# Exchanging rotation halves by ScalarE copies in a hybrid decoder step

## The edit

The halves of units 0 to 3 are copied by ScalarE, four copies of 32x288 a unit, in the slot behind the unit's evacuation; the transfers stay for the other units. The reciprocals for units 4 and 5 are both taken right behind the evacuation two slots later and before that slot's weight split; before, the one for unit 4 stood at the end of the slot ahead and the one for unit 5 behind the split. Units 4 to 7 use four PSUM banks instead of two.

```diff
+TURNED = [u for u in ROTATED if u < U_KAI]
...
+        turned = sem("turned")
...
+        TURN_INC = P // HALF_HD
...
+        def halves_exchanged(u):
+
+            i = index_among(u, ROTATED)
+            if u in TURNED:
+                return turned, TURN_INC * (i + 1)
+            return swapped[i % 2], SWAP_INC * ((i - len(TURNED)) // 2 + 1)
+
...
         def z_bank(u):
 
-            return (6, 7, 1, 2)[u] if u < 4 else 6 + u % 2
+            return (6, 7, 1, 2)[u % 4] if u < 8 else 6 + u % 2
 
         def last_of_bank(u):
 
-            return u - 2 if u >= 6 else u - 4
+            return u - 2 if u >= 10 else u - 4
...
                         load(v)
-                        if v - first["P"] - SWAP_AFTER in ROTATED:
+                        if v - first["P"] - SWAP_AFTER in ROTATED[len(TURNED):]:
                             swap_halves(v - first["P"] - SWAP_AFTER)
...
-                    pool.wait_ge(swapped[i % 2], SWAP_INC * (i // 2 + 1))
+                    pool.wait_ge(*halves_exchanged(u - ROT_DELAY))
...
+            def turn_halves(u):
+
+                i = index_among(u, ROTATED)
+                act.wait_ge(z_ready, u + 1)
+                if i >= 2:
+                    act.wait_ge(z_final, i - 1)
+                for b in range(P // HALF_HD):
+                    to = (b ^ 1) * HALF_HD
+                    nc.scalar.activation(rot_tmp[to:to + HALF_HD, i % 2, :], zloc[u][b * HALF_HD:(b + 1) * HALF_HD],
+                                         ACT.Copy).then_inc(turned, 1)
+
...
                 if u == 0:
                     preload(ACT.Sqrt)
                     root(1)
+                if u - 1 in TURNED:
+                    turn_halves(u - 1)
                 if u - 1 in NORMED:
...
                     nc.vector.tensor_tensor(gates[:, u - U_GATE, :], bank[:, 0:N], rstd[:], ALU.mult).then_inc(z_ready, 1)
+                if u - 2 in NORMED:
+                    key_inverse_rms(u - 2)
                 if u:
                     split_lo(vp + u + AHEAD)
-                if u - 2 == U_KB:
-                    key_inverse_rms(U_KB)
...
-                    dve.wait_ge(swapped[i % 2], SWAP_INC * (i // 2 + 1))
+                    dve.wait_ge(*halves_exchanged(u - ROT_DELAY))
                     nc.vector.tensor_tensor(rot_tmp[:, i % 2, :], rot_tmp[:, i % 2, :], c_(C_SIN, N), ALU.mult).then_inc(rot_ready, 1)
                 for m in late:
                     attend_late(m)
-                if u - 1 == U_KAI:
-                    key_inverse_rms(U_KAI)
```

## The program it belongs to

```python
def rope(x, pos):                    # first half and second half of each 64-wide head
    ...
    x1, x2 = xf[..., :half], xf[..., half:]
    return jnp.concatenate([x1 * cos - x2 * sin, x2 * cos + x1 * sin], axis=-1)

def project(h, pos, w_in, ...):
    qa, ka, va, qi, ki, wi, qb, kb, vb, ga, gb = split_cols(h @ w_in)
    return {
        "qa": rope(rms_norm(qa.reshape(b, t, H_A, HEAD_DIM), q_norm_a), pos),
        "ka": rope(rms_norm(ka.reshape(b, t, HKV_A, HEAD_DIM), k_norm_a), pos),
        "qi": rope(qi.reshape(b, t, H_IDX, D_IDX), pos),          # index queries: no norm
        "ki": rope(ki.reshape(b, t, 1, D_IDX), pos).reshape(b, t, D_IDX),
        "kb": rope(rms_norm(kb.reshape(b, t, HKV_B, HEAD_DIM), k_norm_b), pos),
        ...
    }
```

## Where the time went without the edit

| what | value |
|---|---|
| time, median of 3 runs (lowest to highest) | 633.75 us (633.73 to 634.67) |
| profiled execution: its time / span from first to last instruction | 633.28 us / 631.6 us |
| TensorE matmul busy | 624.0 us, 99% of the span |
| VectorE busy | 417.1 us, 66% |
| ScalarE busy | 296.2 us, 47% |
| GpSimd busy | 137.1 us, 22% |
| granted TensorE clock, mean | 1.000 |
| chain that ended last | PE 93%, DVE 2%, DMA 2%, ACT 1%, SPq 1% |

### Its profile

The page is one execution under the profiler, slowest core; times in us unless marked ns, Lnnn a source line. Parts: engine busy times, 40 slices in busy tenths (PEclk is TensorE's granted clock), DMA queues, the critical chain, the costliest instruction groups (busy, mean ns, idle before and its releaser), DMA issues.

```text
span 631.6 us, 13052 instructions
## 1 busy us (share of the span) xinstructions
PE 624.0 (99%) x4804; PEld 606.7 (96%) x4804; DVE 417.1 (66%) x751; ACT 296.2 (47%) x480; POOL 137.1 (22%) x194
## 2 busy tenths in 40 slices
PE   8999999999999998999999999999999999999998
PEld 6899999999999998988889899999999999999998
DVE  5865656566555468799999849877656566574441
ACT  7644434344433345554744657554435353443330
POOL 1577775000011217663200000360000000000000
PEclk9999999999999999999999999999999999999999
DMA  8767676545545536634232325535454545546430
GB/s 321 273 224 240 209 227 209 180 144 166 190 147 173 193 127 195 219 128 139 81 134 85 117 68 173 185 112 195 138 171 162 168 164 167 158 158 204 164 107 20
DMA packets 34908, 104.79 MB, mean 166 GB/s; under 512 B 6065, under 2 KB 8753, under 8 KB 34865
## 3 DMA queue, kind: packets, MB, share of 16 engines
q1 hardware_dynamic: 30960, 98.50, 46.9%
q0 software_dynamic: 3616, 4.73, 2.6%
q10 hardware_dynamic: 288, 0.99, 0.4%
HBM read 100.21 MB, written 1.70 MB: 161 GB/s over the span
## 4 chain that ended last, share of the span: by engine, by line
PE 93%; DVE 2%; DMA 2%; ACT 1%; SPq 1%; POOL 0%; issue 0%; ACTq 0%
PE ps L1207 29%; PE ps L1209 28%; PE ps L1208 28%; PE ps L1333 2%; DMA x<-in_x 1%; PE ps L1405 1%; PE ps L1364 1%; PE ps L1439 1%; PE ps L1395 1%; DMA tmp<-qi 1%; DVE wlo L856 1%; PE ps L1323 1%; SPq L489 1%; ACT whi L624 0%; PE ps L1216 0%
## 5 line engine op out<-in xcount | busy, mean ns | idle before, releaser
L856 DVE TENSOR_TENSOR wlo<-raw,whi 128x1024 fp32r<-128x1024 f32 (+2 forms) x180 | 217.9, 1215 | 115.5 <-ACT whi L624 115.3
L1207 PE MATMUL ps<-nhi,whi 128*128 128x288 f32 (+1 forms) x944 | 282.9, 300 | 0.4 <-DVE kv L1110 0.4
L1208 PE MATMUL ps<-nlo,whi 128*128 128x288 f32 (+1 forms) x944 | 278.5, 295 | 0.0
L1209 PE MATMUL ps<-nhi,wlo 128*128 128x288 f32 (+1 forms) x944 | 277.6, 294 | 0.0
L624 ACT ACTIVATE whi<-raw 128x1024 fp32r<-128x1024 f32 (+2 forms) x180 | 181.1, 1029 | 122.8 <-PE ps L1209 115.5
L1207 PEld LDWEIGHTS ps<-nhi,whi 128*128 128x128 f32 (+1 forms) x944 | 176.6, 187 | 4.6 <-issue 2.7
L1209 PEld LDWEIGHTS ps<-nhi,wlo 128*128 128x128 f32 (+1 forms) x944 | 177.3, 188 | 0.0
L1208 PEld LDWEIGHTS ps<-nlo,whi 128*128 128x128 f32 (+1 forms) x944 | 176.9, 187 | 0.3
L1207 PE MATMUL ps<-hhi,whi 128*128 128x288 f32 x336 | 99.5, 296 | 0.0
L1208 PE MATMUL ps<-hlo,whi 128*128 128x288 f32 x336 | 99.1, 295 | 0.0
L1209 PE MATMUL ps<-hhi,wlo 128*128 128x288 f32 x336 | 98.8, 294 | 0.0
(11 more groups left out here) (188 smaller groups left out, 673.1 us busy)
## 6 DMA issues: line engine op xcount, KB each, us to landing
raw<-in_weights SPq DMA_DIRECT2D x164, 512.0 KB, 3.5
raw<-in_weights SPq DMA_DIRECT2D x16, 384.0 KB, 3.6
raw<-in_weights SPq DMA_DIRECT2D x4, 256.0 KB, 5.2
kt<-in_cache_kidx_a POOLq DMA_DIRECT2D x32, 32.0 KB, 3.0
kt<-in_cache_k_b POOLq DMA_DIRECT2D x16, 64.0 KB, 3.4
kt<-in_cache_k_a POOLq DMA_DIRECT2D x32, 32.0 KB, 3.1
vb_pg<-in_cache_v_b POOLq DMA_DIRECT2D x16, 64.0 KB, 3.2
cst<-in_constants ACTq DMA_DIRECT2D x1, 948.0 KB, 7.7
```

Source lines behind the costliest of these rows:

```text
L856: nc.vector.tensor_tensor(wlo[:, v % NU, 0:nk, 0:w], raw[:, v % NR, 0:nk, 0:w], whi[:, v % NU, 0:nk, 0:w].bitcast(F32), ALU.subtract).then ...
L1207: nc.tensor.matmul(out[0:w, 0:N], h, hi, start=start and i == 0, stop=False)
L1208: nc.tensor.matmul(out[0:w, 0:N], h, lo, start=False, stop=False)
L1209: ins = nc.tensor.matmul(out[0:w, 0:N], l, hi, start=False, stop=stop and done is not False and i == len(ks) - 1)
```

## Timing with the edit

About level: a run takes 0.45% more time than it did.

| what | before | after |
|---|---|---|
| time, median (lowest to highest) | 634.00 us (633.67 to 634.67, 6 runs) | 636.88 us (636.09 to 637.86, 6 runs) |
| ratio to before, 95% interval | | 1.0045 (1.0033 to 1.0057) |
| profiled execution: its time / span | 633.28 / 631.6 us | 636.54 / 634.9 us |
| TensorE busy | 624.0 us | 624.5 us |
| VectorE busy | 417.1 us | 416.1 us |

The change costs 2.9 us, 0.45%. ScalarE has 7 us more work and TensorE's own work is nearly the same, so the loss must be waiting, or work at a lower clock. The rows of TensorE's timeline after the change that follow (start us, us, instruction, idle before and its releaser) answer to the earlier trace rows; line 1477 is the key square-mean, which stood at line 1455.

A forecast was written before the change was run, and what follows sets the result against it. The prediction took TensorE to bound the stage. About +0.6 us for its wait before the key square-mean and -0.55 us from four banks summed to nothing, giving 633.8 us, range 632.5 to 635.1.

The forecast's parts named there:

- two waits are all there is to win: TensorE idles 1.43 us before the key square-mean and 0.40 us before unit 8; at most 2.2 us to win.
- The copies stand ahead of Square and lengthen the first wait: ScalarE's copies, 1.45 us per four, delay Square of unit 4; TensorE's wait before the key square-mean grows about 0.6 us.
- VectorE evacuates unit 4 at about 235.2 us: On VectorE, without the wait for transfers, unit 4 is evacuated at about 235.2 us instead of 237.52.
- The clock: TensorE behind its wait before the key square-mean: the forecast had no term for a lower clock.
- Four PSUM banks in place of two give 0.55 us: TensorE's wait before unit 8, for the evacuation of unit 6 out of its bank, goes away: 0.55 us won.
- The reciprocals' place costs nothing: On VectorE, the reciprocals' new place is covered by weights split four units ahead; no time added.
- The way to slower, 635.5 us by copies that do not overlap,: ScalarE copies take 1.78 us a unit (+1.3), VectorE slows GpSimd's sum (+0.45): 635.5 us; slower by over 0.2%: 0.19.

## Looking back

### Why the prediction was wrong

The forecast was 633.8 us, no change; measured were 636.88 us against 634.00, a ratio of 1.0045 (1.0033 to 1.0057). The main cause: the 16 copies take 7.4 us of ScalarE and stand in its list ahead of the Square of unit 4 that TensorE waits for. TensorE's wait before the key square-mean grew from 1.43 to 3.29 us, and after that wait its granted clock was 0.50 for part of unit 6, another 1.3 us. With Square and the scaling by the gain behind it put ahead of the last four copies, and nothing else altered, the kernel took 633.78 us, ratio 0.9988 (0.9978 to 0.9998).

- **TensorE bounds the stage, and two waits are all there is to win: right as far as the runs show.** With one copy a unit in place of four, which leaves the exchange out, 0.41 us of the first wait was left and nothing of the second, and the kernel took 632.11 us against 634.42 us.
- **The copies stand ahead of Square and lengthen the first wait: right in mechanism, too small in size.** Counted were 1.45 us for four copies, with an overlap taken from the splits, and 0.6 us more of waiting. The copies do not overlap: they start about 0.47 us apart and four take 1.85 us. For the first two units most of that surplus of 0.4 us each fell into 1.0 us of waiting for GpSimd's first sum that the forecast had put ahead of the third unit's copies. The copies of the third and fourth unit, and splits that do not overlap with copies either, brought Square 1.2 us later than forecast: the wait grew by 1.87 us between matmuls, not by 0.6.
- **VectorE evacuates unit 4 at about 235.2 us: 1.4 us too early, without effect.** It came at 237.06 us, 236.6 with the 0.43 us taken off by which this execution reached the projection later. VectorE's splits had to wait for ScalarE's, which stood behind the copies. Square's data still lay ready for 2.8 us before ScalarE came to them.
- **The clock: left out of the sum, and this is the step that failed outright.** The sum took unit 6 at full rate whatever the wait ahead of it. From one key square-mean to the next TensorE took 5.09 us instead of 3.78, +1.31 us. With matmuls that nobody reads put into the same wait the clock stayed at 1.00, this stretch took 3.79 us, and the kernel 635.16 us.
- **Four PSUM banks in place of two give 0.55 us: right by the trace.** Unit 8 no longer waits, and that stretch is 0.57 us shorter. With the transfers put back and only the banks and the reciprocals' move kept, the ratio was 1.0001 (0.9989 to 1.0014), which is too wide to show half a microsecond.
- **The reciprocals' place costs nothing: right.** The same run shows that it costs nothing beyond that interval.
- **The way to slower, 635.5 us by copies that do not overlap,** was the case that came about in its first half, but priced without the clock. It deserved more weight: the overlap had been seen on instructions over all 128 rows alone.

Measured terms: +1.87 for the wait, +1.31 for the clock, -0.57 for the banks, +2.61 us; the medians differ by 2.88.

### What to carry to other kernels

When work moves to an idle engine, look at what that engine's list holds right behind it: the share of idle time says nothing if the one instruction that the bounding engine waits for stands in the queue, and moving that instruction ahead here gave back the whole loss. Price a long wait of a full-speed TensorE as the wait plus the slow stretch behind it: here the wait that grew from 1.43 to 3.29 us brought another 1.3 us at half clock, and one of 2.23 us did so too, while waits of 1.30 and 1.43 us did not. Count copies on ScalarE by instructions, not by rows: here four of 32 rows took 1.85 us and one of 128 rows 0.45 us.

### What the runs showed of the hardware

- ScalarE's copies of 32 rows do not overlap. They last 0.44 us and start about 0.47 us apart, shifted to other rows or not (1.84 to 1.85 and 1.82 to 1.84 us for four). The Trainium skill ("ScalarE: Activation LUTs", What ACT_TABLE_LOAD costs) states that activations in a row overlap by about 93 ns. The rows over 128 rows agree: a split started 0.35 us after a copy of 0.45 us. The rows of 32 do not. In every one of these pairs an instruction starts on other rows than the one ahead; with the copies unshifted, the first copy behind a split, which starts on the split's rows, did overlap. That the starting row decides fits all these rows, but was not tried by itself. Square and the gain behind it (240.29 and 240.77 us in the change) do not overlap either, but there the program makes ScalarE wait for Square's end.
- The clock. TensorE stood 1.43 us in the kernel before and 1.30 us with Square first, and the granted clock stayed 1.00 behind it. It stood 2.23 us with the transfers back, 3.16 us with the unshifted copies and 3.29 us in the change; behind each of the three the rows show 0.50, and the key square-mean took 1.33 us instead of 0.75.
- GpSimd's sums took 0.80 us in the changed kernel where two of the four of before (at 238.34 and 241.57 us) took 1.68 and 1.67 us. Beside those two a weight split ran on VectorE; beside none of the four in the changed kernel, since VectorE waited for ScalarE's splits. Whether that is the reason was not tested.
